# Six reciprocals of a root mean square, from VectorE's reciprocal to a power of minus one on GpSimd

**Trace summary.** The page is one execution under the profiler, slowest core; times in us unless marked ns, Lnnn a source line. Parts: engine busy times, 40 slices in busy tenths (PEclk is TensorE's granted clock), DMA queues, the critical chain, the costliest instruction groups (busy, mean ns, idle before and its releaser), DMA issues.

```text
span 2496.7 us, 49548 instructions
## 1 busy us (share of the span) xinstructions
PE 2438.2 (98%) x18451; PEld 2243.7 (90%) x18451; DVE 1350.5 (54%) x2798; ACT 913.3 (37%) x1903; POOL 906.1 (36%) x689
## 2 busy tenths in 40 slices
PE   8999999999999999999999999999799999999999
PEld 6877776666888999999999987999799999999999
DVE  3478656776177666665403340643976666653130
ACT  5211146666234333333423351331533333333232
POOL 4234136664602222222443453425022222234443
PEclk9999999999998999999999999999999999999999
DMA  5223258775212222221634411202032222235352
GB/s 179 66 75 99 85 168 258 233 240 170 77 52 68 76 80 87 78 84 62 213 115 140 149 52 34 59 15 81 18 104 82 84 67 84 76 113 176 132 170 99
DMA packets 266612, 268.44 MB, mean 108 GB/s; under 512 B 33387, under 2 KB 175467, under 8 KB 266196
## 3 DMA queue, kind: packets, MB, share of 16 engines
q1 hardware_dynamic: 249668, 242.02, 31.7%
q10 hardware_dynamic: 16784, 24.25, 2.7%
HBM read 221.74 MB, written 44.48 MB: 107 GB/s over the span
## 4 chain that ended last, share of the span: by engine, by line
PE 69%; DVE 3%; POOL 2%; issue 1%; ACT 1%; DMA 0%; POOLq 0%; DVEq 0%; ACTq 0%
PE ps L2220 11%; PE ps L2222 11%; PE ps L2221 11%; PE ps L555 9%; PE ps L2251 7%; PE ps L2252 7%; PE ps L2253 7%; PE ps L600 1%; PE ps L602 1%; PE ps L601 1%; POOL Wl L414 1%; POOL Wh L411 1%; DVE quarters L2018 1%; POOL acc_all L503 0%; PE ps L2796 0%
## 5 line engine op out<-in xcount | busy, mean ns | idle before, releaser
L2220 PE MATMUL ps<-Xh,Rh 128*128 128x258 f32 x1408 | 401.1, 285 | 15.8 <-DVE Xl L2101 15.6
L2222 PE MATMUL ps<-Xh,Rl 128*128 128x258 f32 x1408 | 399.0, 283 | 0.0
L2221 PE MATMUL ps<-Xl,Rh 128*128 128x258 f32 x1408 | 398.3, 283 | 0.0
L2220 PEld LDWEIGHTS ps<-Xh,Rh 128*128 128x128 f32 x1408 | 267.8, 190 | 17.6 <-DVE Xl L2101 16.8
L1993 POOL TENSOR_TENSOR Rl<-raw,Rh 128x512 fp32r<-128x512 f32 x88 | 119.0, 1353 | 416.2 <-ACT Rh L1989 416.2
L2221 PEld LDWEIGHTS ps<-Xl,Rh 128*128 128x128 f32 x1408 | 267.5, 190 | 0.3
L2222 PEld LDWEIGHTS ps<-Xh,Rl 128*128 128x128 f32 x1408 | 267.1, 190 | 0.0
L1993 POOL TENSOR_TENSOR Rl<-rawu,Rh 128x512 fp32r<-128x512 f32 x80 | 108.1, 1352 | 294.2 <-ACT Rh L1989 294.2
L600 PE MATMUL ps<-Wh,Xh 128*128 128x512 f32 x512 | 202.6, 396 | 2.4 <-DVE zt L918 1.8
L602 PE MATMUL ps<-Wh,Xl 128*128 128x512 f32 x512 | 201.8, 394 | 0.0
L601 PE MATMUL ps<-Wl,Xh 128*128 128x512 f32 x512 | 201.2, 393 | 0.0
(11 more groups left out here) (378 smaller groups left out, 6993.9 us busy)
## 6 DMA issues: line engine op xcount, KB each, us to landing
raw<-in_w_gate_up SPq DMA_DIRECT2D x48, 512.0 KB, 5.3
h_dram<-xT SPq DMA_DIRECT2D x44, 516.0 KB, 3.2
rawh<-h_dram SPq DMA_DIRECT2D x88, 258.0 KB, 2.8
s<-in_w_down SPq DMA_DIRECT2D x88, 256.0 KB, 3.0
rawu<-in_w_gate_up SPq DMA_DIRECT2D x40, 512.0 KB, 5.0
kring_home<-in_cache_a_k SPq DMA_DIRECT2D x64, 256.0 KB, 3.6
ring<-in_cache_a_v SPq DMA_DIRECT2D x64, 256.0 KB, 3.6
early_raw<-in_w_down SPq DMA_DIRECT2D x44, 256.0 KB, 2.9
```

What stands on the lines that cost most here:

```text
L2220: nc.tensor.matmul(out, Rh[c][:, cols], xh, start=j == 0, stop=False)
L2221: nc.tensor.matmul(out, Rh[c][:, cols], xl, start=False, stop=False)
L2222: last = nc.tensor.matmul(out, Rl[c][:, cols], xh, start=False, stop=j == 3)
```

**Timings so far.**

| | before |
|---|---|
| median of 3 runs | 2498.61 us |
| profiled execution, own time | 2498.55 us |
| its span in the profile | 2496.7 us |
| PE busy | 2438.2 us (98%) |
| DVE busy | 1350.5 us (54%) |
| ACT busy | 913.3 us (37%) |
| POOL busy | 906.1 us (36%) |
| chain that ended last: PE, DVE, POOL | 69%, 3%, 2% |

**Reference program.**

```python
def rms_norm(x, g):
    xf = x.astype(jnp.float32)
    y = xf * lax.rsqrt(jnp.mean(xf * xf, axis=-1, keepdims=True) + NORM_EPS)
    return (y * g.astype(jnp.float32)).astype(x.dtype)

def swiglu(h, w_gate_up, w_down):
    gu = h @ w_gate_up
    return (jax.nn.silu(gu[..., :D_FF]) * gu[..., D_FF:]) @ w_down

    for layer in range(DEPTH):
        ...
        xp = xp + yp
        xs = xs + ys
        xp = xp + swiglu(rms_norm(xp, norm_ffn[layer]), w_gate_up[layer], w_down[layer])
        xs = xs + swiglu(rms_norm(xs, norm_ffn[layer]), w_gate_up[layer], w_down[layer])
```

**Modification.** The reciprocal of the three blocks ahead of each feed-forward network, six in all, is made on GpSimd: `tensor_tensor` of the root and a broadcast column of -1.0 with `ALU.pow`. A column `minus_one` is placed in SBUF and set once at the start. In GpSimd's order the first block's power comes after one addition of squares of the next block, the second after the last of GpSimd's additions, the third at the start of `ffn_pool`. VectorE keeps its waits for the results in the same places.

```diff
+        minus_one = place("minus_one", [P, 1])
...
-        def norm_rstd(dve, s, p):
+        def norm_rstd(pool, s, p):
             b = LAST_BLOCKS[p]
             n = BLOCKS[b][1]
-            s["root"].wait(dve, p + 1)
-            dve.reciprocal(acc_sq[b][:, 0:n], root[p % 2][:, 0:n]).then_inc(s["rstd"].sem, 1)
+            s["root"].wait(pool, p + 1)
+            pool.tensor_tensor(acc_sq[b][:, 0:n], root[p % 2][:, 0:n], minus_one[:, :].to_broadcast([P, n]), ALU.pow).then_inc(s["rstd"].sem, 1)
...
             for j in range(first):
                 add(j)
-            norm_rstd(dve, norm, 0)
             norm["rstd"].wait(dve, 1)
...
             sums(dve, f, "G", 0)
-            norm_rstd(dve, norm, 1)
             norm["rstd"].wait(dve, 2)
...
             begun = [j for j in range(NB * KT) if last_use(order, j)][1] + 1
+            early = last_of_block(order, LAST_BLOCKS[0]) + 1
             if base == BASE_OUT:
...
                 for j in range(TAIL):
                     add(j)
+                    if j == early:
+                        norm_rstd(pool, norm, 0)
             else:
...
                 for j in range(begun + 2, TAIL):
                     add(j)
+                    if j == early:
+                        norm_rstd(pool, norm, 0)
+            norm_rstd(pool, norm, 1)
...
                     early(0)
-                    norm_rstd(dve, norm, NB - 1)
                     norm["rstd"].wait(dve, NB)
...
-        def ffn_pool(pool, f, beside):
+        def ffn_pool(pool, f, norm, beside):
             def step(i):
+                if is_first(i):
+                    norm_rstd(pool, norm, NB - 1)
                 for c in LOW_POOL:
...
             pool.memset(zeros[:, :], 0.0).then_inc(zero_set, 1)
+            pool.memset(minus_one[:, :], -1.0)
             pool.memset(ones[:, :], 1.0).then_inc(zero_set, 1)
```

More of the change, by code:

```diff
@@ L3168, in _ @@
             residual_pool(pool, BASE_OUT, ORDER_OUT, n1[1], FFN[0])
-            ffn_pool(pool, FFN[0], mixing_pool)
+            ffn_pool(pool, FFN[0], n1[1], mixing_pool)
             to_gmlp_pool(pool)
@@ L3175, in _ @@
             residual_pool(pool, BASE_OC, ORDER_OC, n1[3], FFN[1])
-            ffn_pool(pool, FFN[1], lambda pool, f, n: None)
+            ffn_pool(pool, FFN[1], n1[3], lambda pool, f, n: None)
         @block.tensor
```

**Effect.** The edit cost 12.0% of the run time.

| | before | changed |
|---|---|---|
| median (4 runs each) | 2498.45 us | 2798.72 us |
| lowest to highest | 2497.76 to 2498.89 us | 2797.54 to 2798.95 us |
| ratio, 95% interval | | 1.1204 (1.119 to 1.1218) |
| span of the profiled execution | 2496.7 us | 2796.9 us |

The changed kernel takes 300.3 us more. First the page of its profile: busy times of the engines, four lines of the 40 slices, and the chain that ended last.

What follows compares the result with a forecast made beforehand. TensorE was taken to bound the kernel, waiting on VectorE at each feed-forward network's second half. Per layer the third power adds 4.0 us, the second 2.5, the first nothing: 13 us for both layers, 2512 us, between 2493 and 2550.

Steps and rivals of the forecast that it cites:

- The direction: Whole kernel: slower by over 0.2%, given a chance of 0.56.
- The failing step: Price of one power on GpSimd: a logarithm and an exponential in software, about eight additions, 8 us.
- The sum for the second and third power: Per layer: third costs 8 - 3.96 = 4.0 us, second 8 - 2.55 - 3 = 2.5 us; 13 us for both layers.
- The first power: Block of 256 columns in each layer: said to have the most slack, so nothing was counted.
- The strongest way to the other side: GpSimd's power near its addition's rate: scaling starts 2.60 us earlier per layer, 2493.4 us; faster by over 0.2%, chance 0.16.

**Why the prediction was wrong.**

The direction was right: slower. The time was not: 2512 us were forecast, between 2493 and 2550, and 2798.72 us were measured, 300 us above the kernel before.

**The main cause is the price of GpSimd's power: 159.5 ns for a column, 41, 61.5 and 64 us for blocks of 256, 384 and 392 columns.** The failing step was "a power, a logarithm and an exponential in software, costs about eight additions, 8 us". The factor of eight had no row behind it, and how GpSimd makes a power no run shows. Against its median addition of 1.01 us the power of 384 columns is 61 additions. With an addition in place of the power, at the same places and with the same operands (the reciprocals are left out), the kernel took 2492.93 us, 4.4 us less than the kernel before on that chip; with an exponent of plus one it took 2797.36 us. A power of 256 columns on constant tiles, appended at the end of GpSimd's program, takes the same 41.1 us. It is the operation, and neither the operand, the place nor the value.

**The sum for the second and third power was right.** It said: VectorE can't scale until it has the result, so a third power of X us moves the chain by X less 3.96 us, the time from root to scaling before, and the second costs X less 2.55, its reciprocal before, less about 3 us of slack. With X as measured this is 63.9 - 3.96 = 59.9 us and 61.5 - 2.55 - 3 = 56.0 us in each layer. The traces of the two layers show 60.0 and 59.6 us for the third, and 58.9 less 3.5 and 59.0 less 3.2, which is 55.4 and 55.8, for the second. A kernel with only the third on GpSimd was 116.5 us slower, one with only the second 111.6 us, against 120 and 112 by the sum.

**The first power was counted as nothing, and costs 69.4 us**, the second failure. With it alone on GpSimd the kernel took 2566.74 us against 2497.36. The reason given was "has the most slack", with no row for it. The power is 39.4 us longer than VectorE's reciprocal of that block, and in the changed kernel it made the second root 29.3 us late in layer 0 and 39.8 us in layer 1: there is room for about 10 us of it in layer 0 and for none in layer 1, where the second root had come only 15.3 us after the first. It isn't even needed that somebody reads the result. With the same power made into a spare tile that nobody reads, and all reciprocals on VectorE, the kernel still took 2554.27 us, 57 us more than before. The additions of squares of the next block stood behind the power in GpSimd's order and started when it ended, 41.1 us after its start; the second total waited for them. In the changed kernel VectorE waits for the power as well (46 us in layer 0 with this power alone), and its additions and ScalarE's squares come late by that. The prediction looked at neither way.

**The sum at the size that I believed in.** With powers cut to 48 columns, which take 8.0 us (the reciprocals of the other columns are left out), the kernel was 20.3 us slower (12.5 to 24), where the prediction had 13; with 98 columns and 16.0 us, 64 us slower (56 to 68), where it had 45. The difference at 16 us is the first power: the second root came 4.0 us later than before in layer 0 and 14.2 us in layer 1, 18 us together. So at the assumed price the sum would have been some 7 us short, which the interval there doesn't tell from nothing; about 280 of the 287 us between forecast and measurement come from the real price, by way of all three powers.

**The strongest way to the other side** was a power at the rate of an addition, which would take 5.2 us off. An addition took off 4.4 us; the mechanism was real, and the condition was missed by a factor of over sixty. The most to be won was 0.2%, against a loss without a bound. That asymmetry was in the rows beforehand: it should have widened the range upwards far beyond 2550 us, since no row bounded the price.

The addition itself shows nothing unusual. The Trainium skill's page GPSIMD Engine Reference (section 3, Performance versus the Vector engine) gives 4497 ns for an fp32 addition of 2,048 columns, an estimate of 2.2 ns for a column. The addition of 256 columns measured here, 615 ns, is 2.4 ns for a column, close to that. The power's 159.5 ns are 66 times as much.

**What to carry to other kernels.**

Before work goes to an idle engine, price that very operation on that very engine: an instruction appended where nobody waits for it gives the number in one run, and 2.4 ns and 159.5 ns for a column are the same instruction here with another operation in it. Then look at what stands behind it in that engine's order as well as at what waits for its result; here the first power cost 57 us by the queue alone, with no reader, and 69 us with one. And weigh the prize first: the reciprocals on the chain were 2 x 2.60 us of 2498, so that a price above about 4 us could only lose. Slack is to be read from rows for every layer by itself: the same power had 10 us of it in one and none in the other.

**What was not expected of the hardware.**

- GpSimd's power of fp32 takes 0.3 us + 159.5 ns for a column (32, 128 and 256 columns: 5.4, 20.7 and 41.1 us), against 2.4 ns for a column of an addition.
- Its time is the same for 1, 8, 16, 64 and 128 partitions (20.7 us for 128 columns); only fewer columns made it cheaper.
- It didn't depend on the values and operands tried: exponent -1 or 1, base 2.5 or 1, broadcast column or full tile, 20.7 to 20.8 us each for 128 columns.
- The third power of each layer takes up to 1.0 us more than its columns ask for (9.05 us for 48 columns where the others took 8.02; 63.9 us for 392 where 62.8 would follow, and 63.2 with the third power alone). What makes the difference wasn't tried.
